# The join of w_o in three fp32r products, the final sums on TensorE, the router's last steps later, gate weights in halves

**Trace summary.** One profiled execution on the slowest core, in us unless ns is written; L12 is line 12 of the kernel. 1 busy time (PEld: TensorE's weight loads), 2 busy tenths in 40 slices (PEclk: granted clock), 3 DMA queues, 4 the chain that ended last, 5 costly groups with the idle time before them and its releaser, 6 DMA issues. The chain is left out here.

```text
span 2170.5 us, 29766 instructions
## 1 busy us (share of the span) xinstructions
PE 1997.6 (92%) x12430; PEld 1448.4 (67%) x12430; DVE 1085.8 (50%) x1975; ACT 644.4 (30%) x1206; POOL 105.1 (5%) x121
## 2 busy tenths in 40 slices
PE   8989999999999899999999999777898999989783
PEld 4766588888865566688888877666656788843331
DVE  5376545445445665554445465656346645532113
ACT  3265223223221464222223233333126422101001
POOL 0000000000000000000000000111000000011103
PEclk9999999999999999999999999999999999999897
DMA  8200245332230300232222241000020135699995
GB/s 288 78 1 1 78 155 215 133 116 79 80 134 5 122 1 1 78 108 87 90 105 78 88 155 39 24 3 3 24 78 21 59 98 192 255 359 422 424 422 222
DMA packets 114823, 266.88 MB, mean 123 GB/s; under 512 B 9047, under 2 KB 71870, under 8 KB 105918
## 3 DMA queue, kind: packets, MB, share of 16 engines
q1 hardware_dynamic: 108350, 250.24, 31.3%
q0 software_dynamic: 5760, 12.59, 1.6%
q10 hardware_dynamic: 576, 2.10, 0.2%
HBM read 258.62 MB, written 27.26 MB: 132 GB/s over the span
## 5 line engine op out<-in xcount | busy, mean ns | idle before, releaser
L236 PE MATMUL ps<-arena 64*64 64x64 f32 (+10 forms) x6374 | 783.7, 339 | 93.5 <-DMA arena<-in_moe_w_gu 17.6
L236 PEld LDWEIGHTS ps<-arena 64*64 64x64 f32 (+2 forms) x6374 | 437.5, 149 | 403.4 <-issue 286.8
L395 DVE TENSOR_SCALAR arena<-arena 128x1024 int32<-128x1024 int32 (+1 forms) x225 | 150.4, 669 | 122.0 <-PE ps L242 83.6
L246 PE MATMUL ps<-arena 128*128 128x128 f32 (+3 forms) x1182 | 161.3, 281 | 39.1 <-DVE arena L916 17.4
L246 PEld LDWEIGHTS ps<-arena 128*128 128x128 f32 (+3 forms) x1182 | 134.1, 150 | 86.9 <-issue 42.1
L240 PE MATMUL ps<-HTr,WH1r 128*128 128x512 f32 (+1 forms) x448 | 169.2, 378 | 2.4 <-ACT WH1r L402 1.2
L240 PE MATMUL ps<-HTr,WH0r 128*128 128x512 f32 (+1 forms) x448 | 169.3, 378 | 1.2 <-ACT T16r L1106 1.2
L402 ACT ACTIVATE WH0r<-arena 128x1024 fp32r<-128x1024 f32 x86 | 91.5, 1064 | 195.6 <-DVE slot2r L398 83.5
L242 PE MATMUL ps<-T16r,WH1r 128*128 128x512 f32 (+1 forms) x384 | 144.0, 375 | 0.0
L242 PE MATMUL ps<-T16r,WH0r 128*128 128x512 f32 (+1 forms) x384 | 143.9, 375 | 0.0
L402 ACT ACTIVATE WH1r<-arena 128x1024 fp32r<-128x1024 f32 x82 | 87.2, 1064 | 186.1 <-DVE slot0r L398 98.0
(11 more groups left out here) (525 smaller groups left out, 2955.5 us busy)
## 6 DMA issues: line engine op xcount, KB each, us to landing
arena<-in_moe_w_gu SPq DMA_DIRECT2D x30, 2048.0 KB, 26.1
arena<-in_w_gate_up SPq DMA_DIRECT2D x44, 1024.0 KB, 7.3
arena<-in_moe_w_down SPq DMA_DIRECT2D x32, 1024.0 KB, 29.7
arena<-in_w_down SPq DMA_DIRECT2D x8, 2048.0 KB, 7.7
arena<-in_w_in SPq DMA_DIRECT2D x7, 2048.0 KB, 8.2
arena<-in_w_in SPq DMA_DIRECT2D x9, 1024.0 KB, 5.4
arena<-in_w_o SPq DMA_DIRECT2D x4, 2048.0 KB, 7.8
arena<-in_w_down SPq DMA_DIRECT2D x4, 1536.0 KB, 6.8
```

The costliest lines, as they stand in the source:

```text
L236: return e.matmul(o, l, r, start=start, stop=stop, skip_group_check=True)
L246: return e.transpose(o, i, ident[0:n, 0:n])
L395: e.tensor_scalar(h.bitcast(I32), raw.bitcast(I32), -4096, None, ALU.bitwise_and).then_inc(*v_half.up(*name, "mask"))
```

**Old kernel.**

| | us |
|---|---|
| time, median of 3 | 2172.14 (2171.66 to 2177.26) |
| profiled execution, its time | 2172.33 |
| its span | 2170.5 |
| TensorE busy | 1997.6 (92%) |
| VectorE busy | 1085.8 (50%) |
| ScalarE busy | 644.4 (30%) |
| GpSimd busy | 105.1 (5%) |
| HBM over the span | 132 GB/s |

**Computes.**

```python
# first block, for each of 2 layers
o = jnp.concatenate([tok, mo], axis=-1) @ w_o[i]          # (512, 1024) @ (1024, 1024)
x = x + rms_norm(o, g_mix_post[i])
h = rms_norm(x, g_ffn_pre[i])
gu = h @ w_gate_up[i]
...
# second block, end of its layer: 32 experts, 2 for each token
h2 = rmsnorm(x, ffn_norm_g[l])
x = x + hier_moe(h2, ...)      # gate and up weights (1024, 512), down weights (256, 1024) for each expert
return rmsnorm(x, final_norm_g)
```

**Patch.**

- w_o: the first bank of the token tiles 1 to 3 is computed by `mm3`. The halves of its weights and of the attention's output are made during the stage; the first gate weights' halves, made ahead of it before, are now made in pieces between the norm steps.
- Router: the last steps of VectorE (numbers of the further blocks, places and weights for the final sums) go behind the first block's row moves.
- Gate weights of blocks 3 to 14 come in halves of their rows, as those of block 15 did, and the product waits for the second halves at its middle.
- Final sums: X and the first expert's rows, times a diagonal matrix of their weights, are summed in PSUM by TensorE; VectorE adds the second expert's rows in halves of 512. The first token tile's scaling goes from ScalarE and GpSimd to VectorE.

```diff
@@ -408,17 +408,17 @@
         chunk = lambda a: lambda ap: ap[:, a:a + 1024]
         high = lambda j: WH[wh_of[j]]
 
-        def v_take(e, j, n):
+        def v_take(e, j, n, start=0):
 
             e.wait_ge(*d_ring[j % 3][j])
             if j in wh_before:
                 m, step = slot_done.get(wh_before[j], (d_ring[0], 0))
                 e.wait_ge(*m[step])
-            for a in range(0, n, 1024):
+            for a in range(start, n, 1024):
                 v_split(e, high(j), SL[j % 3], chunk(a), "w", j, a)
 
-        def a_take(e, j, n):
-            for a in range(0, n, 1024):
+        def a_take(e, j, n, start=0):
+            for a in range(start, n, 1024):
                 a_split(e, high(j), chunk(a), "w", j, a)
 
         halves = lambda j: (high(j)[1], SL[j % 3][1])
@@ -1051,7 +1051,7 @@
             e.tensor_tensor(tile_of(i)(lo[1]), tile_of(i)(HTf), tile_of(i)(hi[0]), ALU.subtract).then_inc(
                 *v_half.up(*tag, i))
 
-        def v_post_step(e, tag, i):
+        def v_post_step(e, tag, i, mean_beside=lambda: None, square_beside=lambda: None):
 
 
             z, c = POST[tag], slice(i, i + 1)
@@ -1060,6 +1060,7 @@
                 e.wait_ge(*vec.last)
                 e.scalar_tensor_tensor(MS[:, c], MS_H[:, c], eps6, MS_H[:, 4 + i:5 + i], ALU.add, ALU.add).then_inc(
                     *v_post.up(*tag, "mean", i))
+                mean_beside()
             if i and not (late and i == 3):
                 v_post_out(e, tag, i - 1, 0)
             if i < NT:
@@ -1071,6 +1072,7 @@
             if i:
                 v_post_out(e, tag, i - 1, 1)
             if i < NT:
+                square_beside()
                 e.wait_ge(*a_post[(*tag, "x", i)])
                 e.tensor_scalar(MS2[:, c], MS2[:, c], eps6, None, ALU.add).then_inc(*v_post.up(*tag, "mean2", i))
                 e.wait_ge(*g_pow[(*tag, "x", i)])
@@ -1114,40 +1116,103 @@
                 g_root(e, MS[:, i:i + 1], RS[:, i:i + 1], v_post[(*tag, "mean", i)], *tag, i)
                 g_root(e, MS2[:, i:i + 1], RS2[:, i:i + 1], v_post[(*tag, "mean2", i)], *tag, "x", i)
 
+        WOL = [None] + [both(f"WL{i}", U0 + c, 1024) for i, c in enumerate((7168, 13312, 14336))]
+        WOH = [[both(f"WO{l}{k}", U0 + 20480 - 5120 * l + 1024 * k, 1024) for k in range(4)] for l in range(2)]
+
         def p_wo(e, l):
+
+
             tag = ("wo", l)
             e.wait_ge(*v_att["o", (l, 3, 3)])
             for i in range(NT):
+                ts = slice(i * P, (i + 1) * P)
                 for h in range(2):
                     if i == 0:
                         loaded(e, WOJ(l, h))
-                    w = slot_w(512)(slot(WOJ(l, h)))
+                    elif h == 0:
+                        e.wait_ge(*a_half["O", l, i])
+                    w, lo = [slot_w(512)(x) for x in SL[WOJ(l, h) % 3]]
                     bk = bank(e, (*tag, h, i), v_post, (*tag, "half", h, i))
                     for k in range(8):
-                        t = mm(e, bk, HT[:, k, i * P:(i + 1) * P], w[:, k, :], k == 0, k == 7)
+                        if i and h == 0:
+                            if i == 1 and k % 2 == 0:
+                                e.wait_ge(*a_half["W", l, k // 2])
+                            hi = WOH[l][k // 2][1][:, k % 2 * 512:k % 2 * 512 + 512]
+                            t = mm3(e, bk, (k3(T16r)[:, k, ts], WOL[i][1][:, k * P:(k + 1) * P]), (hi, lo[:, k, :]), k == 0, k == 7)
+                        else:
+                            t = mm(e, bk, HT[:, k, ts], w[:, k, :], k == 0, k == 7)
                     t.then_inc(*p_post.up(*tag, "bank", h, i))
                 if i:
                     p_post_turn(e, tag, i - 1)
             for h in range(2):
                 slot_done[WOJ(l, h)] = (p_post, (*tag, "bank", h, 3))
 
+        def v_o_halves(e, l, i):
+            raw, hi = [tile_of(i)(ap) for ap in (HTf, T16f)]
+            e.tensor_scalar(hi.bitcast(I32), raw.bitcast(I32), -4096, None, ALU.bitwise_and).then_inc(
+                *v_half.up("O", l, i, "mask"))
+            e.wait_ge(*vec.last)
+            e.tensor_tensor(WOL[i][1].rearrange("p (k t) -> p k t", k=8), raw, hi, ALU.subtract).then_inc(*v_half.up("O", l, i))
+
+        def v_wo_halves(e, l):
+
+            j = WOJ(l, 0)
+            raw, lo = SL[j % 3]
+            e.wait_ge(*d_ring[j % 3][j])
+            for k in range(4):
+                e.tensor_scalar(WOH[l][k][0].bitcast(I32), chunk(1024 * k)(raw).bitcast(I32), -4096, None,
+                                ALU.bitwise_and).then_inc(*v_half.up("W", l, k, "mask"))
+            e.wait_ge(*vec.last)
+            e.wait_ge(*p_post["wo", l, "bank", 0, 0])
+            for k in range(4):
+                e.tensor_tensor(chunk(1024 * k)(lo), chunk(1024 * k)(raw), WOH[l][k][0], ALU.subtract).then_inc(
+                    *v_half.up("W", l, k))
+
         def v_wo(e, l):
+
             tag = ("wo", l)
-            v_take(e, GUJ(l, 0), 4096)
+            nothing = lambda: None
+            gate = lambda k: lambda: v_take(e, GUJ(l, 0), 1024 * k + 1024, 1024 * k)
+            beside = [(lambda: v_o_halves(e, l, 3), gate(0)), (nothing, gate(2)), (nothing, nothing), (nothing, nothing)]
+            e.wait_ge(*vec.last)
+            v_o_halves(e, l, 1)
+            v_wo_halves(e, l)
+            v_o_halves(e, l, 2)
             e.wait_ge(*d_row["mix", l])
             for i in range(NT):
                 for h in range(2):
                     v_post_half(e, tag, h, i)
-                v_post_step(e, tag, i)
+                v_post_step(e, tag, i, *beside[i])
+                if i < 2:
+                    gate(1 + 2 * i)()
             v_post_end(e, tag)
 
+        def a_o_high(e, l, i):
+            e.wait_ge(*v_half["O", l, i])
+            e.activation(tile_of(i)(T16r), tile_of(i)(T16f), ACT.Copy).then_inc(*a_half.up("O", l, i))
+
         def a_wo(e, l):
+
             tag = ("wo", l)
-            a_take(e, GUJ(l, 0), 4096)
-            for i in range(NT):
+            gate = lambda k: a_take(e, GUJ(l, 0), 1024 * k + 1024, 1024 * k)
+            a_o_high(e, l, 1)
+            a_post_half(e, tag, 0, 0)
+            for k in range(4):
+                e.wait_ge(*v_half["W", l, k])
+                e.activation(WOH[l][k][1], WOH[l][k][0], ACT.Copy).then_inc(*a_half.up("W", l, k))
+            a_post_half(e, tag, 1, 0)
+            a_o_high(e, l, 2)
+            a_post_step(e, tag, 0)
+            a_o_high(e, l, 3)
+            gate(0)
+            gate(1)
+            for i in range(1, NT):
                 for h in range(2):
                     a_post_half(e, tag, h, i)
                 a_post_step(e, tag, i)
+                if i == 1:
+                    gate(2)
+                    gate(3)
             a_post_step(e, tag, NT)
 
 
@@ -2531,6 +2596,14 @@
             e.wait_ge(*p_ro["idx"])
             for q in range(2):
                 one_hot_place("more", q, PRT)
+
+        def v_router_end(e):
+
+            def go(*name):
+
+                e.wait_ge(*vec.last)
+                return v_ro.up(*name)
+
             e.scalar_tensor_tensor(SLT, CX, 128.0, PRT, ALU.mult, ALU.add).then_inc(*v_ro.up("place_row"))
             XB3 = XB[0:1, :].rearrange("p (b n) -> p b n", b=NX)
             e.tensor_tensor(XB3, XEND[0:1, :].unsqueeze(1).broadcast_to((1, NX, 32)),
@@ -2561,8 +2634,8 @@
         d_dn = [mark(f"down{i}_in", queue, 16) for i in range(RING)]
         d_gat = [mark(f"rows{i}_in", queue, 16) for i in range(2)]
         d_y = [mark(f"block{i}_out", queue, 16) for i in range(2)]
-        d_half = [mark(f"gate_up{i}_second_in", queue, 16) for i in range(2)]
-        LAST = 15
+        d_half = [mark(f"gate_up{i}_second_in", queue, 16) for i in range(RING)]
+        in_halves = lambda n: RING // 2 <= n < 16
         WGU = [place("GU0", 16384, 4096), place("GU1", 8192, 4096), at("GU2", 20480, 4096),
                at("GU3", 15360, 4096), place("GU4", 12288, 4096), HTf]
         WDN = [at(f"DN{x}", c, 2048) for x, c in enumerate((0, 6272, 2048, 4096, 8320, 10368))]
...
@@ -2632,12 +2702,15 @@
         def s_experts(e, n):
 
             for m in [n + 1] if n not in (15, NB - 1) else []:
-                for u in (2 * m, 2 * m + 1):
-                    if u >= RING:
+                us = [u for u in (2 * m, 2 * m + 1) if u >= RING]
+                for u in us:
+                    if in_halves(m):
+                        e.wait_ge(*p_mo["up", (u - RING) // 2])
+                        s_gate_up_half(e, u, 0, d_gu[u % RING].up(u))
+                    else:
                         s_gate_up(e, u)
-                if m == LAST:
-                    for x in range(2):
-                        s_gate_up_half(e, 2 * m + x, 1, d_half[x].up("in"))
+                for u in us if in_halves(m) else []:
+                    s_gate_up_half(e, u, 1, d_half[u % RING].up(u))
             for u in (2 * n, 2 * n + 1):
                 if u >= RING:
                     s_down(e, u)
@@ -2672,6 +2745,7 @@
```

(63 more changed lines are left out.)

**Outcome.** The kernel needs nearly the same time, 0.32% less.

| | before | changed |
|---|---|---|
| median | 2173.37 us (8 runs) | 2167.31 us (2165.06 to 2171.4, 8 runs) |
| ratio to before | | 0.9968, 95% interval 0.9957 to 0.9978 |
| span of the profiled execution | 2170.5 us | 2164.4 us |
| TensorE busy | 1997.6 us | 2012.7 us |
| DMA packets | 114,823 | 118,280 |

The change is faster by 7.0 us (0.32% of 2173), with an interval of 4.8 to 9.3 us. Ratios go by the fast runs: one run of the join alone (2669 us, at a granted clock of 0.715) and three of the six runs of the last experiment (2365 to 2374 us) are left out. The forecast was 2157 us, some 15 us less than before.

What follows compares the result with a forecast made beforehand. TensorE was taken to bound the w_o joins, the weight stream the expert blocks, the last gathered rows and VectorE the end. Savings of 8 + 2.4 + 3.5 + 1.5 = 15.4 us gave 2157 us, range 2152 to 2163.

Steps and rivals of the forecast that it cites:

- The w_o join: In the w_o joins of two layers, three banks each save 1.35 us by going from fp32 to fp32r: 8 us.
- the later router steps: At the expert start, TensorE's 2.40 us wait for row moves goes: 2.4 us, perhaps another microsecond.
- the new final sums: At the kernel's end, VectorE's last sum of 2.10 us becomes two halves of about 1.4 us: 1.5 us saved.
- the gate weights in halves of their rows: From block 13 on, products start almost at once; about 3.5 us of the gain reach the last down product.
- strongest rival: No gain: w_o weight halves late, norms delayed, smaller loads slow the stream 2%, about 4 us; about 2170 us.

Runs made afterwards that it cites:

- the last experiment: Changed kernel with gate loads of blocks 3 to 14 split by partitions, 64 each, product waiting for both: 2328 to 2374 us, ratio 1.0721.

**Why the prediction was wrong: one of four terms had the wrong sign.**

**The main cause.** The change saved 7.0 us, and not the 15.4 that the forecast added up. The w_o join, the later router steps and the new final sums saved about what had been forecast; the gate weights in halves of their rows, forecast to save 3.5 us, cost time. With whole loads and all other parts of the change the kernel took 0.9944 of the time before, 12.2 us less (9.1 to 15.2 us); with the halves 0.9968, 7.0 us less. The halves put alone into the kernel before made it 2.2 us slower (interval 0.2 to 4.3 us). The other three parts had been forecast at 11.9 us together; each put alone into the kernel before, they saved 5.9, 4.1 and 2.0 us, 12.0 in sum. So the miss, 2167 us where 2157 was said, is the sign of this one term. Its size is less sure: 5.2 us by the two ratios, whose intervals leave some 1 to 9 us, and 2.2 us alone.

**Why the halves give nothing.** The forecast read a wait of 4.79 us for gate weights and a gate and up product of 9.74 us behind it, in block 13 of the 16 expert blocks, as time on the path. With the halves alone in the kernel before, that product did start 4.3 us and end 4.7 us sooner, counted from the release of the next loads; the last down product still started 1.1 us later. The weights stream without a pause (DMA share 1.01), and the last two down products of the kernel before already waited for their weights, by 1.10 and 1.26 us where a down product whose weights are there waits 0.56 us for its activation. TensorE had caught up with the stream by then, although the product of block 13 had run at a mean granted clock of 0.72. Its time in block 13 was slack. The forecast even said that the stream would be the bound; it then had no ground for any gain beyond an earlier start of that stream, and it gave 3.5 us. These two waits say so, and the second stood in a row that the forecast quoted for its start time alone. The slack at the end was thin, 1.24 us over both waits, so it holds for this balance of the two: with the router's order alone, TensorE and not the stream set the end of the profiled execution.

**Why they cost.** The forecast took the stream to stay as fast, and named a loss of 2% only as its strongest rival. In the same 140 us window it ran at 424 GB/s before and at 423 with whole loads in the changed kernel, but at 420 with halves, both in the changed kernel and alone in the kernel before. That is 0.7 to 1% of some 200 us, 1.5 to 2 us. From the release of the next loads to the last down product the changed kernel took 222.94 us, with whole loads 221.10 us. Of these 1.84 us, 0.99 stand ahead of the last down product but one, which waited 2.11 us for its weights in both kernels with halves (0.92 us with whole loads). The other 0.85 us stand behind it: in the changed kernel that product took 5.35 us in place of 3.65, at a mean granted clock of 0.68, part of it at 1.2 GHz, and the product after it waited 0.85 us less. The rest of the 5.2 us between the two kernels' timed savings is in no stretch of the two profiles, whose spans differ by 2.3 us; where it arose stays open. The Trainium skill (SBUF — State Buffer, "The DMA setup-cost knee") says that each transfer has a fixed cost and asks for the largest single transfer. The direction agrees; with 28.4 us from issue to landing of a 1 MB load in a full queue (median) no row here shows that cost by itself. Whether it is the packets of 8 KB in place of 16 KB, the doubled number of loads or their order, first halves of both experts and then second halves, is open. The run made to tell them apart, two loads of 64 partitions each, halved the rate and so told neither.

**The join of w_o was right.** Forecast: 1.35 us saved on each of six banks that go from fp32 to three fp32r products, 8 us in all, with the preparation of the halves hidden behind the first tile. In the trace of the changed kernel a bank saved 1.27 us, 7.6 us in all, and no wait appeared in the join; the norms behind the second feed-forward came 7.99 us earlier, of which 0.39 us stood already ahead of the first join. Alone in the kernel before it saved 5.9 us in the timed runs, with an interval (2.4 to 9.1 us) that holds 8.

**The router's order was right, and the price of what follows was missed.** Forecast for the router's last steps behind the first block's row moves: 2.4 us of wait, perhaps 1 us more. The row moves came 2.7 us sooner behind the reload of X. From their end to the end of block 0's gate and up product it took 7.4 us in place of 8.6, with a granted clock of 1.00 from 1905 to 1910 us where it was 0.66 before, and the next loads were released 3.8 us sooner. But the two loads ahead of them in the queue were issued no sooner, and TensorE was itself near the bound at the end: with this part alone 1.3 us of the 3.8 were given back in the profile. The timed gain was 4.1 us (1.7 to 6.3 us).

**The final sums were right.** Forecast: 1.5 us, with VectorE's last sum in two halves of together 1.4 us in place of 2.10. The two halves took 1.40 us. From the first gather to the end it took 24.3 us in place of 26.2; alone in the kernel before it took 24.7 us, and the timed gain was 2.0 us, interval 0 to 4.1 us.

**A difference between two profiles that is no effect.** Between the second feed-forward and the reload of X, 1284 to 1828 us, the code is unchanged, yet the changed kernel took 3.45 us longer. Seven profiles of seven kernels with the same code there gave 544.1 to 547.5 us, with short stretches of low clock in different places, and the least of it in the two quickest. The profile of the kernel before was the quickest of them. One profile against one is good for a stretch whose rows are explained; a difference of totals under some 3 us tells nothing.

**What to carry to other kernels.**

Where a transfer stream is the bound, look at the last waits before its end: if TensorE waits there for weights beyond its plain wait, ending its earlier products sooner only makes that wait longer, and so starting products on half of their data gained nothing here. Splitting loads was not free even at a megabyte each, so split only the load whose landing is the last to be waited for, and put a number on the rate of the stream with and without. A bundle of four changes should be priced part by part, each alone or taken out: here the best version is the bundle without one of them.

**What the runs showed of the hardware.**

- Two loads of 64 partitions each, in place of one of 128, halved the rate: 220 GB/s at a DMA share of 1.02, where row halves over all partitions moved 420. The Trainium skill says so (SBUF — State Buffer, "Door 1: The DMA port swizzle" and "Can I just issue two DMAs to hit both halves?"): partitions 0 to 63 reach half of the ports, and two such transfers do not add up. Its figure for loads over 64 partitions, some 218 GB/s, lies near the 220 measured. A third of the bytes here came in down loads over all 128 partitions, though; if these had kept 420 GB/s, the mean would have been some 260 (an estimate from the page's 218 and the measured 420), so they were slowed too.
- Row halves of 1 MB in place of loads of 2 MB lowered the rate of this full queue from 424 or 423 to 420 GB/s.
- Low-clock stretches of TensorE came and went in unchanged code: the same 544 us of work varied by 3.45 us over seven kernels, and the two quickest had the least time at low clock.
